# One PSUM eviction per output chunk, alpha moved into the stream, and eight modulation columns moved to the output projection

## The diff under test

Where the stream is scaled: `factor_and_bias` in the input projection of a block-one layer now multiplies by `alpha` times the norm's factor and bias (`gba`), so the residual needs no alpha. `GemmResidual` makes its residual in one operation, PSUM times gate plus `x`, in all its uses; `tmp` and the semaphore `scaled` are gone, and `psum_free` takes its place. In `Proj1` the modulation chunks number 12 and not 16; the eight columns of part 5 (the experts' gate) ride in the output projection of the mixers, one column per output chunk. ScalarE, not VectorE, copies the index weights, ahead of the rectifying, and bank 6 becomes the fourth bank of the scores.

```diff
@@ -516,17 +516,18 @@
 
     N = N_CH
     PAIRS = (N_ROPE + 1) // 2
-    MODS = 4 * KD // 2
+    MODS = 3 * KD // 2
 
     def __init__(self, nc, M, A, l, B, ctx, scratch):
         self.nc, self.M, self.A, self.l, self.B = nc, M, A, l, B
         self.s = s = take(M, STREAM + "h_f32 h_high h_done psum_free raw_done rot_done t1 t2 turned index_done rope_in "
                                       "r0 r1 bias_in cond_in sig summed added scored rectified taken step iw_done norm affine conv_in")
-        self.keys = SelectKeys(nc, M, s, B, range(1), (2, 3, 7), scratch)
+        self.keys = SelectKeys(nc, M, s, B, range(1), (2, 3, 7, 6), scratch)
         room = (B.V[:].rearrange("p (u n) d -> p u n d", u=2), B.bias[:].rearrange("p t k -> p (t k)")[:, 0:D])
         self.R = ModulationDirect(nc, M, ctx, s, modulation(A, l, 2), A["b_ada"][l], A["cond"][0], 2 * KD, 2, 1, M.mod,
                                   room, 4)
         self.S = Stream(nc, M, ctx, s, proj_weights(A, l), N_CH, None, KP_most=2 * KD)
+        self.gba = ctx.enter_context(nc.sbuf_tensor(f"{M.blocks}_norm_alpha", [P, 2, KD], F32))
 
         self.rope = B.bias[:, 2:4]
         self.t1 = scratch[0][:, 0:2]
...
@@ -613,7 +614,14 @@
             else:
                 copy(n, u)
 
-        S.highs(act, None, lambda: self.R.sigmoid(act), begun=2, also=(self.PAIRS + 1, lambda: self.keys.rectify(act, 0)),
+        def select():
+
+            act.wait_ge(s["index_done"], 1)
+            nc.scalar.activation(B.iw[:], M.PS[:, 6, 0:TT * NH_I], ACT.Copy,
+                                 scale=NH_I ** -0.5 * HD ** -0.5).then_inc(s["iw_done"], 1)
+            self.keys.rectify(act, 0)
+
+        S.highs(act, None, lambda: self.R.sigmoid(act), begun=2, also=(self.PAIRS + 1, select),
                 outs=((N_ROPE // 2, copy_and_swap), (self.PAIRS, copy_one_swapped), (self.PAIRS + 1, copy),
                       (self.S.pairs - 1, copy)))
 
...
@@ -628,9 +636,11 @@
         for k in (KD - 2, KD - 1):
             split_rows(nc, s, M.hR, k, M.hT[:, k, :], dve)
         self.S.first_lows(dve)
+        nc.vector.tensor_scalar(self.gba[:], M.gb[:], float(ALPHA), None, ALU.mult).then_inc(s["affine"], 1)
         dve.wait_ge(s["h_f32"], KD)
+        dve.wait_ge(s["affine"], 1)
         for k in range(KD):
-            factor_and_bias(nc, M, k).then_inc(s["affine"], 1)
+            factor_and_bias(nc, M, k, self.gba).then_inc(s["affine"], 1)
 
         dve.wait_ge(s["rope_in"], 16)
 
...
@@ -654,18 +664,10 @@
             turn(n, n % 2)
             R.chunk(dve, n - 2)
         turn(N_ROPE - 1, 0)
-        MIDDLE = MODS - 2
-        for n in range(N_ROPE // 2 * 2 - 2, MIDDLE):
-            R.chunk(dve, n)
         self.gates.magnitudes(dve)
-        dve.wait_ge(s["index_done"], 1)
-        nc.vector.tensor_scalar(B.iw[:], M.PS[:, 6, 0:TT * NH_I], NH_I ** -0.5 * HD ** -0.5, None,
-                                ALU.mult).then_inc(s["iw_done"], 1)
         dve.wait_ge(s["iw_done"], 1)
         self.keys.choose(dve)
-        for n in range(MIDDLE, MODS):
-            R.chunk(dve, n)
-        R.plus_one(dve, MODS, (2, 4, 5))
+        R.plus_one(dve, MODS, (2, 4))
         self.gates.sums(dve)
 
     def room_free(self, eng):
...
@@ -839,12 +841,14 @@
             return self.M.PS[:, self.banks[h % 2], h // 2 * (T // 2):h // 2 * (T // 2) + w]
         return self.M.PS[:, self.banks[n % len(self.banks)], 0:w]
 
-    def scores(self, pe, j):
+    def scores(self, pe, j, bank_free=None):
         t, room = TT - 1 - j, len(self.banks)
         for h in range(NH_I):
             n, w, b = self.number(j, h), P * (t + 1), HD * (h % 2)
             if n >= room:
                 pe.wait_ge(self.s["taken"], n - room + 1)
+            if bank_free:
+                bank_free(h)
             self.nc.tensor.matmul(self.bank(n, w), self.B.PT[b:b + HD, C_IQ + h // 2, t * P:(t + 1) * P],
                                   self.B.PT[b:b + HD, C_IK, 0:w], start=True, stop=True).then_inc(self.s["scored"], 1)
 
...
@@ -1683,18 +1688,17 @@
 
 
 
-    def __init__(self, nc, M, ctx, weights, src, spans, gate, alpha, following, mix=None, ride=None, stats=False,
-                 up=None, room=None, centre=None):
-        self.nc, self.M, self.src, self.spans, self.gate, self.alpha = nc, M, src, spans, gate, alpha
-        self.mix, self.up, self.KP = mix, up, weights[1]
-        self.s = s = take(M, STREAM + "h_high h_done psum_free scaled r0 r1 bias_in cond_in sig summed added" + Stats.NAMES
+    def __init__(self, nc, M, ctx, weights, src, spans, gate, following, mix=None, ride=None, stats=False,
+                 up=None, room=None, centre=None, late_part=None):
+        self.nc, self.M, self.src, self.spans, self.gate = nc, M, src, spans, gate
+        self.mix, self.up, self.KP, self.late_part = mix, up, weights[1], late_part
+        self.s = s = take(M, STREAM + "h_high h_done psum_free r0 r1 bias_in cond_in sig summed added" + Stats.NAMES
                           + Centre.NAMES)
         self.centre = Centre(nc, M, ctx, s, *centre, (1, 2)) if centre else None
         self.NS, self.TW = len(spans), sum(n for _, n, _ in spans)
         self.S = Stream(nc, M, ctx, s, weights, KD, following, up.S if up else None)
-        self.tmp = room[0] if room else ctx.enter_context(nc.sbuf_tensor(f"{M.blocks}_out_t", [P, 1, self.TW], F32))
         self.ride = Modulation(nc, M, ctx, s, *ride) if ride else None
-        self.sums = Stats(nc, M, ctx, s, self.TW, room[1:] if room else None) if stats else None
+        self.sums = Stats(nc, M, ctx, s, self.TW, room) if stats else None
 
     def sync(self, sp):
         def early(sp):
...
@@ -1777,11 +1781,13 @@
             S.wait(pool, "split_done", 2)
             for n in range(2, KD):
                 S.low(pool, n, n % 2)
+                if R:
+                    R.load_next(pool, n // 2, n % 2)
                 if n >= 4:
-                    pool.wait_ge(self.s["scaled"], self.NS * (n - 1))
+                    pool.wait_ge(self.s["psum_free"], self.NS * n)
                     self.centre.gather(pool, n - 3)
             for k in (KD - 3, KD - 2):
-                pool.wait_ge(self.s["scaled"], self.NS * (k + 2))
+                pool.wait_ge(self.s["psum_free"], self.NS * (k + 3))
                 self.centre.gather(pool, k)
             return
         if self.mix is not None:
...
@@ -1847,21 +1851,13 @@
                 if R:
                     R.chunks(dve, i, u)
                 S.wait(dve, "used", 2 * i + u + 3)
-                dve.wait_ge(s["scaled"], 2 * NS * i + NS * (u + 1))
-                off = 0
                 for a, (t0, nt, c) in enumerate(self.spans):
                     g = M.mod[:, bass.ds((self.gate * KD + 2 * i + u) * 2 + c, 1)]
-                    nc.vector.tensor_scalar(tmp[:, 0, off:off + nt], M.PS[:, 4 * u + a, 0:nt], g, None,
-                                            ALU.mult).then_inc(s["psum_free"], 1)
-                    off += nt
-                off = 0
-                for a, (t0, nt, c) in enumerate(self.spans):
-                    dve.wait_ge(s["psum_free"], 2 * NS + 2 * NS * i + NS * u + a + 1)
                     x = M.xT[:, bass.ds(2 * i + u, 1), t0:t0 + nt]
-                    nc.vector.scalar_tensor_tensor(out=x, in0=x, scalar=float(self.alpha),
-                                                   in1=tmp[:, 0:1, off:off + nt],
-                                                   op0=ALU.mult, op1=ALU.add).then_inc(s["scaled"], 1)
-                    off += nt
+                    nc.vector.scalar_tensor_tensor(out=x, in0=M.PS[:, 4 * u + a:4 * u + a + 1, 0:nt], scalar=g, in1=x,
+                                                   op0=ALU.mult, op1=ALU.add).then_inc(s["psum_free"], 1)
+        if self.late_part is not None:
+            R.plus_one(dve, KD, (self.late_part,))
         if self.centre:
             self.centre.vector(dve)
         if self.sums:
...
@@ -2646,8 +2642,9 @@
                 B.Y = tensor(inner, "lin_y", [P, 4, T])
                 attend1(nc, M, A, B)
                 linear_mixers(nc, M, B)
-            gemm_residual(nc, M, out_weights(A, l), M.hR, [(0, T, 0)], 2, ALPHA, None, mix=B.mixT,
-                          centre=(A["ln_mix"][l], (3, 4), ALPHA))
+            gemm_residual(nc, M, out_weights(A, l), M.hR, [(0, T, 0)], 2, None, mix=B.mixT,
+                          centre=(A["ln_mix"][l], (3, 4), ALPHA), late_part=5,
+                          ride=(modulation(A, l, 1), A["b_ada"][l], A["cond"][0], 5 * KD, 1, 1, M.mod, None, 6))
         with ExitStack() as ctx:
             D_ = Buffers()
             D_.gate = tensor(ctx, "slot_gate", [P, NB])
...
@@ -3485,8 +3482,8 @@
         M.hR = tensor("h_parts", [P, 2, KD, TW], F32R)
         hid = tensor("hidden", [P, 2, max(rounds), TW], F32R)
 
-        sl, tmp = tensor("silu", [P, 3, TW]), tensor("out_t", [P, 1, TW])
-        room = (tmp, sl, tmp[:, 0, 0:2 * P].rearrange("p (c q) -> p c q", q=P))
```

(28 more changed lines are left out.)

## What the kernel has to compute

```python
# first stack, layers l = 0, 1; alpha = (2 * DEPTH) ** 0.25
mod = (silu(c) @ w_ada[l] + b_ada[l])
sh_m, sc_m, g_m, sh_f, sc_f, g_f = split(mod, 6)
h = x * (1 + sc_m) + sh_m
mix = token_mixers(h, ...)            # projection, rope, top-128 key selection, attention, retention, mLSTM; @ w_out
x = layer_norm(alpha * x + (1 + g_m) * mix, g, b)
h = x * (1 + sc_f) + sh_f
x = layer_norm(alpha * x + (1 + g_f) * moe_ffn(h), g, b)
# second stack, i = 0, 1 (a latent of 512 and, in i = 0, a context of 256 tokens)
x = x + g_m * mixer(modulate(rmsnorm(x), ...))
x = x + g_f * (silu(h @ w_gate) * (h @ w_up)) @ w_down
```

## Baseline

| what | value |
|---|---|
| median time | 3085.56 us |
| profiled execution: time / span | 3087.3 us / 3085.5 us |
| PE busy | 2675.1 us, 87% |
| VectorE busy | 1548.3 us, 50% |
| ScalarE busy | 1015.1 us, 33% |
| GpSimd busy | 797.3 us, 26% |
| mean granted TensorE clock | 0.927 |

### Profiler output for the unedited kernel

One profiled execution on the slowest core, in us unless ns is written; L12 is line 12 of the kernel. 1 busy time (PEld: TensorE's weight loads), 2 busy tenths in 40 slices (PEclk: granted clock), 3 DMA queues, 4 the chain that ended last, 5 costly groups with the idle time before them and its releaser, 6 DMA issues. The chain is left out here.

```text
span 3085.5 us, 41877 instructions
## 1 busy us (share of the span) xinstructions
PE 2675.1 (87%) x14928; PEld 1990.3 (65%) x14928; DVE 1548.3 (50%) x2971; ACT 1015.1 (33%) x1607; POOL 797.3 (26%) x393
## 2 busy tenths in 40 slices
PE   2999879977898869958778889989999797899997
PEld 2776453335684633327776678878888686678886
DVE  6677652336886442346607654653637472441112
ACT  3646331116456232123126532112122341231222
POOL 0442031102450311102310113222333230334443
PEclk9999879988998979979988989999999897899999
DMA  6640048943620169734520111432414120222322
GB/s 247 215 159 34 14 167 333 354 159 135 235 83 20 42 258 360 269 100 156 197 75 1 35 62 62 143 105 81 149 63 163 69 71 13 69 95 82 108 85 78
DMA packets 99992, 397.04 MB, mean 129 GB/s; under 512 B 16984, under 2 KB 26616, under 8 KB 79616
## 3 DMA queue, kind: packets, MB, share of 16 engines
q1 hardware_dynamic: 70896, 302.23, 27.8%
q0 software_dynamic: 28800, 92.30, 7.9%
q10 hardware_dynamic: 144, 0.52, 0.0%
HBM read 488.85 MB, written 23.59 MB: 166 GB/s over the span
## 5 line engine op out<-in xcount | busy, mean ns | idle before, releaser
L406 POOL TENSOR_TENSOR 17_w_part<-weights_raw,17_w_part 128x2048 fp32r<-128x2048 f32 (+2 forms) x44 | 146.8, 3339 | 405.3 <-ACT 17_w_part L360 405.3
L2604 DVE TENSOR_TENSOR ffn_silu<-ffn_silu,PS 128x512 f32<-128x512 f32 x66 | 37.6, 597 | 414.0 <-ACT ffn_silu L2586 414.0
L2350 PE MATMUL PS<-one_weights_more,10_h_tokens 128*64 128x512 f32 (+1 forms) x1024 | 230.6, 603 | 2.7 <-DVE 10_h_tokens L2460 2.7
L246 PE MATMUL PS<-ffn_h_parts,17_w_part 128*128 128x512 f32 (+1 forms) x640 | 203.7, 339 | 8.6 <-DVE ffn_out_t L1854 7.8
L406 POOL TENSOR_TENSOR 31_w_part<-weights_raw,31_w_part 128x2048 fp32r<-128x2048 f32 (+2 forms) x36 | 149.8, 4163 | 212.8 <-ACT 31_w_part L360 212.8
L247 PE MATMUL PS<-ffn_h_parts,17_w_part 128*128 128x512 f32 (+1 forms) x640 | 202.5, 338 | 0.0
L406 POOL TENSOR_TENSOR 3_w_part<-weights_raw,3_w_part 128x1024 fp32r<-128x1024 f32 (+1 forms) x52 | 142.7, 2744 | 212.9 <-ACT 3_w_part L360 212.8
L2586 ACT ACTIVATE ffn_silu<-PS 128x512 f32<-128x512 f32 x66 | 32.4, 526 | 404.3 <-PE PS L251 378.4
L2350 PEld LDWEIGHTS PS<-one_weights_more,10_h_tokens 128*64 128x64 f32 x1024 | 78.3, 139 | 132.8 <-issue 127.6
L246 PE MATMUL PS<-one_mix_parts,3_w_part 128*128 128x512 f32 x352 | 142.7, 405 | 16.0 <-ACT 3_w_part L360 16.0
L247 PE MATMUL PS<-one_mix_parts,3_w_part 128*128 128x512 f32 x352 | 140.9, 400 | 0.0
(11 more groups left out here) (668 smaller groups left out, 6675.8 us busy)
## 6 DMA issues: line engine op xcount, KB each, us to landing
one_weights_more<-in_w_gu SPq DMA_DIRECT2D x128, 1024.0 KB, 9.4
one_weights_more<-in_w_down SPq DMA_DIRECT2D x64, 1024.0 KB, 8.4
weights_raw<-in_f_gu SPq DMA_DIRECT2D x44, 1024.0 KB, 4.8
one_values<-in_w_ada POOLq DMA_DIRECT2D x32, 1024.0 KB, 6.5
weights_raw<-in_w_proj SPq DMA_DIRECT2D x60, 512.0 KB, 3.6
ffn_shared<-in_w_ada POOLq DMA_DIRECT2D x24, 1024.0 KB, 6.9
weights_raw<-in_w_ada SPq DMA_DIRECT2D x32, 512.0 KB, 9.4
two_ab_mod_w<-in_w_ada POOLq DMA_DIRECT2D x16, 1024.0 KB, 5.3
```

The source lines that it names most:

```text
L246: nc.tensor.matmul(out, w[0], x[1], start=(j == 0), stop=False)
L406: self.nc.gpsimd.tensor_tensor(self.part[:, u, 1], self.raw[:, u], self.part[:, u, 0].bitcast(F32), ALU.subtract).then_inc(self.count["spl ...
L2350: mm = nc.tensor.matmul(M.PS[rows(h), 2 + i % 2, :], h_[:, i % 2, k, rows(h)], weights(i, h, k * 2 * FE), start=(k == 0), stop=(k == KD - 1))
L2604: ins = nc.vector.tensor_tensor(sl[:, u, off:off + nt], sl[:, u, off:off + nt], M.PS[:, 4 * u + 2 + a, 0:nt], ALU.mult)
```

## Timing with the edit

Change in run time: -0.98%.

The changed kernel took 3055.73 us (median of 4 runs, 3052.04 to 3058.76), against 3085.61 us for the kernel before, measured with it (4 runs): a ratio of 0.9902, 95% interval 0.9885 to 0.9919, which is 30 us less. The profiled execution of it spans 3057.1 us.

A forecast was written before the change was run, and what follows sets the result against it. The prediction took TensorE to set the pace: 13 us from the input projection, plus 6 from the residual, minus 2 for the ride, plus 2 from block two's down projections, made 19 us less, 3067 us, range 3056 to 3079.

The forecast's parts named there:

- The residual's term: Output projections and block-two ends: one operation from PSUM replaces multiply and add, saving about 0.75 us each, near 6 us in all.
- the down projections of block two: Block two's down projections: TensorE's 7.8 us wait for VectorE's evictions may shrink, counted as 2 us.
- The projection: Block one's input projections: a fourth score bank removes a 5.2 us TensorE wait per layer; with faster matmuls, 13 us.
- the clock: Input projection, behind the stall: if TensorE stays awake, some ten matmuls gain 0.2 us each, up to 2 us a layer.
- The price of the ride: Output projections: riding columns add about 1.5 us of VectorE per chunk inside idle time; 2 us charged for two layers.
- The loss that the forecast feared: Output projections: every riding block late, evictions held 2 us past the second bank's cover, costing 32 us, 3098 us; slower 0.04.

## Afterwards

### Why the prediction was right in direction and wrong in size

The forecast was 3067 us, 3056 to 3079, from a sum of 19 us less; the measured time is 3055.73 us, 30 us less, just under the range.

**The main cause.** The one-operation residual (one VectorE operation, PSUM times gate plus the stream, where there had been a multiply out of PSUM and an addition of two SBUF tensors) carries about two thirds of the gain. With it alone (modulation columns, their place and the three score banks as before; alpha in the stream and the copy of the index weights on ScalarE stayed) the kernel took 3065.44 us, 21 us below the 3086.23 us of the kernel before in the same runs (15 to 28 by the interval). With the whole change but the residual put back to two operations through SBUF it took 3078.5 us, 22.8 us above the changed kernel and 9 us below the kernel before. Much of this is less the saved operation than that the old addition, with both inputs in SBUF, was held while GpSimd worked. With the rest of the change in place, two operations with the product left in PSUM took 3060.93 us, 17.6 us less than two through SBUF, at the same number of operations, and their longest addition of 512 columns fell from 4674 ns to 693 ns. In the kernel before the holding came to 41 us of VectorE's time (104.2 us of additions where 63.0 would do). How the 21 us divide there between holding and the saved operation no run separates: 6.2 of the 17.6 us lie in block one's output projections, where the riding columns had moved the additions into GpSimd's work.

**The residual's term was the step that failed.** It priced the addition by one undisturbed 0.75 us, and counted it only at the ends of stages, near 6 us, and 2 us for the down projections of block two. But the addition's time depends on when GpSimd works: with 512 columns it took 0.69 us undisturbed, and 9 of the 16 additions in block two's first output projection took over 1 us, up to 2.9. In the down projections that carry columns VectorE does a round of four reductions, a small addition of 128 x 4 and the residual per chunk, and two rounds of the kernel before stood 8.4 us apart, as far apart as GpSimd's splits (small additions at 2004.66 and 2013.02 us, splits at 2003.50 and 2011.92). VectorE had no slack left, and a longer hold delays the banks: behind the small addition that took 4.35 us, to 2025.79 us, VectorE came to the next chunk's residual only at 2033.87 us, and TensorE waited 7.8 us for it, to 2035.14. With the change the stretch of 67.9 us became 60.9 and the last 9.6 us became 5.3, 11.3 us where 2 were counted for the waits and at most 1.3 for that end. The shorter round brought the small addition ahead of GpSimd's long split: it started 0.63 us before the split of 4.63 us, and took 0.16:

```profile
2003.19 0.16 DVE L1343 TENSOR_TENSOR mod_next<-18_mod_acc,18_mod_b 128x4 f32 x1 [0.17 <-DVE 18_mod_acc L1338]
...
2003.82 4.63 POOL L406 TENSOR_TENSOR 17_w_part<-weights_raw,17_w_part 128x2048 fp32r<-128x2048 f32 x1 [5.39 <-ACT 17_w_part L360]
```

The two small additions before it were still held, up to 2.27 us, but TensorE's longest wait for VectorE in the stretch was 1.5 us. Freeing only the small addition in the kernel before left TensorE waiting 6.0 us, because the hold went to the residual (4.95 us for a pair that takes 1.0 undisturbed); freeing only the residual, as two operations, left 8.7 us; freeing both, with the number of operations unchanged, left 2.4 us and a stretch of 61.1 us.

The Trainium skill, page "GPSIMD Engine Reference", section "1. Specifications", says that the SBUF interfaces are shared with VectorE, with contention for VectorE instructions that have two SBUF inputs or run in a 2-port mode. The traces agree for the two inputs: the same residual addition took up to 4674 ns with both inputs in SBUF and at most 693 ns with one in PSUM.

**The projection was right in place, too small, and its reason was wrong.** The forecast put 13 us down to a fourth PSUM bank for the key scores, which would spare TensorE a wait of 5.2 us in each layer, and held the two modulation chunks behind the selection for free. The stretches shrank by 9.8 and 8.8 us. But most of that came with three banks too: the kernel then took 3054.76 us, no more than with four, and its stretches were only 1.8 us longer each. Once the columns are gone, VectorE takes the first score early, and the fourth waits 0.70 us. With three banks and the columns back it took 3065.44 us, about 11 us more. With four banks and the columns back it took 3067.06 us: no wait at the fourth score, and TensorE waited 6.12 us at a later selection. Some 4 us of that wait are an estimate of a hold, an addition of the gates that took 4.84 us beside a GpSimd split and 0.68 in the kernel before. A wait that is taken away at one bank moves on while the engine behind it stays late. That bears on the chunks behind the selection too: VectorE's 8.24 us of idle time after them in the kernel before were gone in this run, since TensorE was no longer late. What the chunks ahead of the selection and those behind it cost, each by itself, no run separates. The extra size came in part from the clock, which the forecast had named with up to 2 us a layer: in the kernel before the granted clock was 0.50 from 172 to 177 us, right behind the wait, and matmuls took 0.63 us; after the change it was 1.00 and they took 0.40. In layer 0 the half clock lasted about 6 us, so it cost some 3 us, an estimate from 0.43 us between two matmuls against 0.23.

**The price of the ride was about right, but by the residual's grace.** The forecast charged 2 us for both layers for the eight columns that ride in the output projections. Output projections with the one-operation residual took 59.5 and 59.2 us with the riding columns and 59.5 and 57.6 without. With two operations through SBUF they took 64.9 and 63.4, against 61.9 and 58.8 in the kernel before: there the moved columns give back 7.6 of the 18.6 us that they save in the projections. The whole times do not show that the parts need each other: 21 us for the residual alone and 9 us for the rest alone add up to the 30 us of both, with intervals of several us.

**The loss that the forecast feared did not come.** Late column blocks were to hold the evictions in all chunks. VectorE did wait for blocks, 4.35 us at one chunk and at most 1.46 at the others of that layer, but PSUM's second bank covered it: TensorE waited there for the last eviction alone, 0.20 us.

What is not settled is the share of each part by place. Between the two traces the input projections gave 18.6 us and the stretches with the residual 13.3, where the runs say 21 us for the residual alone and 9 to 11 us for the rest. The difference is spread over stretches that vary by up to 5 us between executions; it was not followed further.

### What to carry to other kernels

Read the spread of a VectorE operation's duration at one shape, not the mean: when the shortest is 0.7 us and the longest 2.9 us, look which engine's row ends at the same time, and give the operation an input from PSUM, or let it begin outside GpSimd's work. Beside GpSimd's splits, fusing a multiply from PSUM with an addition is worth the held time too, which can be several times the operation's own. And before a bank is added to remove a wait, ask whether the engine that frees it would still be late at the next wait.

### What the runs showed of the hardware that was not expected

A VectorE addition of 128 x 4 with both inputs in SBUF took 4.35 us where it takes 0.16 undisturbed, and ended within 0.03 us of the GpSimd operation of 4.62 us that had started 0.30 us earlier.

What counts is which of the two begins first. In the kernel before, 28 of the residual's additions began while GpSimd was idle and had a GpSimd operation begin before their end, and none was held; this is one, with GpSimd's row behind it:

```profile
406.94 0.69 DVE L1861 SCALAR_TENSOR_TENSOR xT<-xT,7_out_t 128x512 f32 x1
```

```profile
407.03 2.87 POOL L406 TENSOR_TENSOR 7_w_part<-weights_raw,7_w_part 128x1024 fp32r<-128x1024 f32 x1 [1.32 <-ACT 7_w_part L360]
```

Of the 23 that began during an elementwise operation of GpSimd, 18 were held. An addition that began while GpSimd was issuing a DMA was held too, and through the two GpSimd operations that followed in a row, 4.67 us where it takes 0.69. This was in the changed kernel with the residual put back to two operations through SBUF:

```profile
388.14 4.67 DVE L1868 SCALAR_TENSOR_TENSOR xT<-xT,7_out_t 128x512 f32 x1
```

```profile
387.99 0.57 POOL L1313 DMA_DIRECT2D 7_mod_w<-in_w_ada  x1 [0.68 <-DVE mod L1343]
388.57 1.31 POOL L1611 TENSOR_TENSOR inverse_roots<-inverse_roots,xT 128x512 f32<-128x512 f32 x1
389.83 2.43 POOL L406 TENSOR_TENSOR 7_w_part<-weights_raw,7_w_part 128x1024 fp32r<-128x1024 f32 x1
```

Two SBUF inputs are not the only case: in the kernel before a cast of 128 x 512 from SBUF to SBUF took 2.42 us where the shortest of its shape takes 0.43, and ended 0.28 us after the GpSimd split in which it had begun. With one of the addition's two inputs in PSUM, none of the 104 additions took over 0.693 us, beside the same GpSimd splits.
